# Three constants on a semaphore of their own, and a row sum moved behind the filter network

### What is the reference?

```python
def hyena_filters(L, w1, b1, w2, b2, w3, b3, w4, freq):
    ...
    z = jnp.concatenate([t, jnp.cos(f * w), -jnp.sin(f * w)], axis=-1)   # (2048, 33)
    h = jnp.sin(fr * (z @ w1.astype(f32) + b1.astype(f32)))
    h = jnp.sin(fr * (h @ w2.astype(f32) + b2.astype(f32)))
    h = jnp.sin(fr * (h @ w3.astype(f32) + b3.astype(f32)))
    h = h @ w4.astype(f32)
    ...

def spatial_gating(z, ln_g, ln_b, w_s, b_s):
    ...
    v = layer_norm(v, ln_g, ln_b)
    ...
    v = jnp.einsum('gpq,bnqgc->bnpgc', w_s, v) + b_s.T[:, :, None]
    return u * v.reshape(B, L, SGU_WIDTH)
```

### Which lines change?

The transfers of feat, mlp_w and cols are taken out of the twelve and issued first, ahead of GpSimd's memsets, on the semaphore mlp_in. The network waits for that one. The row sum, with the wait for the other nine constants and for the memsets, comes behind the network on TensorE and VectorE; ScalarE waits for these ahead of the third layer.

```diff
--- before.py
+++ after.py
@@ -118,7 +118,7 @@
 
 def setup_order():
 
-    order = [("rowsum",)] + [("mlp", l, c) for l in range(3) for c in range(4)]
+    order = [("mlp", l, c) for l in range(3) for c in range(4)] + [("rowsum",)]
     for t in range(19):
         if 1 <= t:
             order += [("turn", t - 1, h) for h in range(2)]
@@ -128,7 +128,7 @@
     return {what: n for n, what in enumerate(order)}
 
 
-CONSTS = "ident cols w_spatial w_router w4 dft_h feat g1_row mg_row mlp_w bs_row hy_bias".split()
+CONSTS = "ident w_spatial w_router w4 dft_h g1_row mg_row bs_row hy_bias".split()
 
 
 
@@ -355,6 +355,7 @@
 
     s.consts_loaded = sem("consts_loaded")
     s.zeros_ready = sem("zeros_ready")
+    s.mlp_in = sem("mlp_in")
     s.hi_ready = sem("hi_ready")
     s.w_ready = sem("w_ready")
     s.block_done = sem("block_done")
@@ -580,6 +581,9 @@
 def pool_program(nc, pool, b, s, d, t, out):
 
     m_of = setup_order()
+    for name, buffer in (("feat", b.feat), ("mlp_w", b.mlp_w), ("cols", b.cols)):
+        src = t["c_" + name]
+        pool.dma_start(buffer[0:src.shape[0]], src).then_inc(s.mlp_in, 16)
     pool.memset(b.k3[64:128, 0, :], 0.0).then_inc(s.zeros_ready, 1)
     pool.wait_ge(s.zeros_ready, 1)
     pool.memset(b.k3[0:64, 1, :], 0.0).then_inc(s.zeros_ready, 1)
@@ -587,7 +591,7 @@
     pool.memset(b.ones, 1.0).then_inc(s.zeros_ready, 1)
     pool.wait_ge(s.zeros_ready, 3)
     pool.memset(b.halo, 0.0).then_inc(s.zeros_ready, 1)
-    tables = [b.ident, b.cols, b.w_spatial, b.w_router, b.w4, b.dft_h, b.feat, b.g1_row, b.mg_row, b.mlp_w, b.bs_row, b.hy_bias]
+    tables = [b.ident, b.w_spatial, b.w_router, b.w4, b.dft_h, b.g1_row, b.mg_row, b.bs_row, b.hy_bias]
     for name, buffer in zip(CONSTS, tables, strict=True):
         src = t["c_" + name]
         pool.dma_start(buffer[0:src.shape[0]], src).then_inc(s.consts_loaded, 16)
@@ -850,11 +854,7 @@
             pe.wait_ge(s.main_free, n - 3)
         return b.main[n % 4]
 
-    pe.wait_ge(s.consts_loaded, 16 * len(CONSTS))
-    pe.wait_ge(s.zeros_ready, 4)
-
-    pe.matmul(main_bank(0), b.ones, b.w_spatial.rearrange("p g c -> p (g c)"), start=True, stop=True).then_inc(s.main_full, 1)
-
+    pe.wait_ge(s.mlp_in, 48)
     for l in range(3):
         for c in range(4):
             m = main_bank(m_of[("mlp", l, c)])
@@ -862,6 +862,9 @@
                 pe.wait_ge(s.sin_done, 4 * (l - 1) + c + 1)
             src = [b.feat[0:66], b.h_one, b.feat][l][:, c * CH:(c + 1) * CH]
             pe.matmul(m, b.mlp_w[0:66 if l == 0 else P, l, :], src, start=True, stop=True).then_inc(s.main_full, 1)
+    pe.wait_ge(s.consts_loaded, 16 * len(CONSTS))
+    pe.wait_ge(s.zeros_ready, 4)
+    pe.matmul(main_bank(m_of[("rowsum",)]), b.ones, b.w_spatial.rearrange("p g c -> p (g c)"), start=True, stop=True).then_inc(s.main_full, 1)
     pe.wait_ge(s.k3_ready, 1)
     k3 = b.k3.rearrange("p s (j k) -> p s j k", k=T2)
     for n in range(19):
@@ -1213,11 +1216,10 @@
 
     for _ in range(AHEAD):
         split_hi()
-    act.wait_ge(s.consts_loaded, 16 * len(CONSTS))
-    act.wait_ge(s.zeros_ready, 4)
-    n_sin = 0
-    links = 0
     for l in range(3):
+        if l == 2:
+            act.wait_ge(s.consts_loaded, 16 * len(CONSTS))
+            act.wait_ge(s.zeros_ready, 4)
         for c in range(4):
             act.wait_ge(s.arg_ready, 4 * l + c + 1)
             cols = slice(c * CH, (c + 1) * CH)
@@ -1547,17 +1549,7 @@
 
     for _ in range(AHEAD):
         split_lo()
-    dve.wait_ge(s.consts_loaded, 16 * len(CONSTS))
-    dve.wait_ge(s.zeros_ready, 4)
-
-    dve.wait_ge(s.main_full, 1)
-    for g in range(GRP):
-        ins = dve.scalar_tensor_tensor(out=b.spatial_bias[:, g, :], in0=b.main[0][:, g * P:(g + 1) * P],
-                                       scalar=b.cols[:, COL_SGU_B + g:COL_SGU_B + g + 1], in1=b.bs_row[:, g, :],
-                                       op0=ALU.mult, op1=ALU.add)
-        if g < GRP - 1:
-            done(ins)
-    ins.then_inc(s.main_free, 1)
+    dve.wait_ge(s.mlp_in, 48)
     for l in range(3):
         for c in range(4):
 
@@ -1576,6 +1568,17 @@
             dve.tensor_scalar(b.reduced[:, c % 2, :], b.arg, float(np.float32(np.pi)) , -float(np.float32(np.pi)), ALU.min, ALU.max
                               ).then_inc(s.arg_ready, 1)
             dve.wait_ge(s.arg_ready, i + 1)
+    dve.wait_ge(s.consts_loaded, 16 * len(CONSTS))
+    dve.wait_ge(s.zeros_ready, 4)
+    n = m_of[("rowsum",)]
+    dve.wait_ge(s.main_full, n + 1)
+    for g in range(GRP):
+        ins = dve.scalar_tensor_tensor(out=b.spatial_bias[:, g, :], in0=b.main[n % 4][:, g * P:(g + 1) * P],
+                                       scalar=b.cols[:, COL_SGU_B + g:COL_SGU_B + g + 1], in1=b.bs_row[:, g, :],
+                                       op0=ALU.mult, op1=ALU.add)
+        if g < GRP - 1:
+            done(ins)
+    ins.then_inc(s.main_free, 1)
     dve.wait_ge(s.sin_done, 12)
     dve.memset(b.k3[64:128, 1, 0:1], 0.0).then_inc(s.k3_ready, 1)
     for n in range(19):
```

### What does the profiler show before the change?

One profiled execution on the slowest core, in us unless ns is written; L12 is line 12 of the kernel. 1 busy time (PEld: TensorE's weight loads), 2 busy tenths in 40 slices (PEclk: granted clock), 3 DMA queues, 4 the chain that ended last, 5 costly groups with the idle time before them and its releaser, 6 DMA issues.

```text
span 3631.3 us, 48590 instructions
## 1 busy us (share of the span) xinstructions
PE 3212.5 (88%) x16957; PEld 2591.7 (71%) x16958; DVE 1849.4 (51%) x2593; ACT 1360.6 (37%) x1946; POOL 282.2 (8%) x400
## 2 busy tenths in 40 slices
PE   4659999999578869999999999538999999999997
PEld 1347777777322658878788888317999999999996
DVE  6336565665312233533433434465666666666774
ACT  3333333333234122322322323314444544454654
POOL 1100100000000010010100100100100000010021
PEclk7879999999669679999999999768999999999998
DMA  3652324232376452342442523604666666667885
GB/s 118 233 211 86 133 96 139 90 129 97 108 232 193 165 203 94 125 170 93 148 142 93 198 98 107 256 23 153 205 210 211 200 213 213 197 203 236 301 298 183
DMA packets 162038, 599.42 MB, mean 165 GB/s; under 512 B 18990, under 2 KB 19566, under 8 KB 156574
## 3 DMA queue, kind: packets, MB, share of 16 engines
q1 hardware_dynamic: 114352, 406.26, 32.9%
q0 software_dynamic: 47568, 191.59, 16.3%
HBM read 495.01 MB, written 104.86 MB: 165 GB/s over the span
## 4 chain that ended last, share of the span: by engine, by line
PE 72%; DMA 10%; DVE 8%; issue 6%; ACT 3%; POOL 1%; POOLq 0%; SPq 0%; ACTq 0%; DVEq 0%
PE psum L843 21%; PE psum L845 21%; PE psum L844 21%; DMA fft_c<-in_fft_tables_dram 2%; DMA hT_scratch<-h_stage 2%; PE psum L1192 2%; DMA acc_scratch<-x_res 1%; PE psum L1172 1%; PE psum L1180 1%; DMA piece<-br_scratch 1%; PE psum L1186 1%; PE psum L1033 1%; ACT w_hi L1208 1%; DMA decay<-in_decay_dram 1%; DVE small L1697 1%
## 5 line engine op out<-in xcount | busy, mean ns | idle before, releaser
L1541 DVE TENSOR_TENSOR w_lo<-w_raw,w_hi 128x1024 fp32r<-128x1024 f32 x664 | 811.7, 1224 | 722.6 <-ACT w_hi L1208 702.9
L1208 ACT ACTIVATE w_hi<-w_raw 128x1024 fp32r<-128x1024 f32 x664 | 698.1, 1053 | 376.4 <-PE psum L845 349.8
L843 PE MATMUL psum<-h_lo,w_hi 128*128 128x512 f32 x1408 | 561.3, 399 | 43.2 <-DVE h_lo L1942 27.6
L843 PE MATMUL psum<-xin_lo,w_hi 128*128 128x256 f32 x2048 | 582.5, 284 | 9.5 <-DVE w_lo L1541 7.9
L845 PE MATMUL psum<-xin_hi,w_lo 128*128 128x256 f32 x2048 | 581.8, 284 | 0.0
L844 PE MATMUL psum<-xin_hi,w_hi 128*128 128x256 f32 x2048 | 579.0, 283 | 0.0
L844 PE MATMUL psum<-h_hi,w_hi 128*128 128x512 f32 x1408 | 557.6, 396 | 0.0
L845 PE MATMUL psum<-h_hi,w_lo 128*128 128x512 f32 x1408 | 557.5, 396 | 0.0
L843 PEld LDWEIGHTS psum<-xin_lo,w_hi 128*128 128x128 f32 x2048 | 389.0, 190 | 10.8 <-DVE w_lo L1541 8.1
L844 PEld LDWEIGHTS psum<-xin_hi,w_hi 128*128 128x128 f32 x2048 | 388.8, 190 | 0.6
L845 PEld LDWEIGHTS psum<-xin_hi,w_lo 128*128 128x128 f32 x2048 | 387.6, 189 | 0.0
(11 more groups left out here) (318 smaller groups left out, 4336.8 us busy)
## 6 DMA issues: line engine op xcount, KB each, us to landing
w_raw<-in_moe_blocks_dram SPq DMA_DIRECT2D x380, 512.0 KB, 4.2
w_raw<-in_p_blocks_dram SPq DMA_DIRECT2D x260, 512.0 KB, 3.5
piece<-br_scratch POOLq DMA_DIRECT2D x30, 512.0 KB, 6.0
hT_scratch<-h_stage POOLq DMA_DIRECT2D x5, 2048.0 KB, 13.9
h_raw<-hT_scratch POOLq DMA_DIRECT2D x20, 512.0 KB, 6.7
piece<-hT_scratch POOLq DMA_DIRECT2D x20, 512.0 KB, 9.2
x_in<-in_x_dram POOLq DMA_DIRECT2D x16, 512.0 KB, 5.4
decay<-in_decay_dram POOLq DMA_DIRECT2D x8, 1024.0 KB, 9.8
```

Source lines behind the costliest of these rows:

```text
L843: pe.matmul(o, a[0], c[1], start=first, stop=False)
L1208: act.activation(b.whi[slot], b.raw[slot], ACT.Copy).then_inc(s.hi_ready, 1)
L1541: dve.tensor_tensor(b.wlo[slot], b.raw[slot], b.whi[slot].bitcast(F32), ALU.subtract).then_inc(s.w_ready, 1)
```

### What were the times without the change?

| | us |
|---|---|
| median of three runs | 3632.22 |
| the profiled execution, its own time | 3632.92 |
| its span in the trace | 3631.3 |
| TensorE (PE) busy | 3212.5 (88%) |
| VectorE (DVE) busy | 1849.4 (51%) |
| ScalarE (ACT) busy | 1360.6 (37%) |
| mean granted clock of TensorE | 0.931 of full speed |

### What was predicted before the run?

A chain of single waits bounds the start, then VectorE the network. First arg 17.2 us earlier, less 0.3 us for bias rows, is about 17 us: 3632.2 - 17 = 3615 us, range 3609 to 3621 us.

### What happened to the run time?

Change in run time: -0.4%.

Measured: 3619.01 us, the median of six runs (3615.03 to 3625.59), against 3634.23 us for the kernel before in the six runs that are compared with it (3629.22 to 3637.26). The ratio is 0.996, with a 95% interval of 0.9947 to 0.9973: the kernel is faster, by 10 to 19 us, with 14.5 us (0.4% of 3634) in the middle.

What follows compares the result with a forecast made beforehand.

Steps and rivals of the forecast that it cites:

- a chain of single waits: Kernel start: nothing but three weight splits runs until the last constant, hy_bias, lands; TensorE starts at 23.84 us, first arg 27.66.
- the network shifts as a block: Filter network: its twelve VectorE rounds of about 3.68 us stay as they are and start 17.2 us earlier.
- The row sum: Ahead of the network: 2.08 us row sum and 1.51 us bias rows leave; beside the last sines these cost about 0.3 us.
- The landing of the three constants: Kernel start: feat, mlp_w and cols (762 KB), issued first, land at 6 to 9 us; first arg near 10.5 us.
- three weight splits of VectorE: Ahead of the network on VectorE: the splits, which ended at 9.4 us, may end near 10 us with the transfers shared.
- the decay tables: Setup behind the network: first rows and decay tables are in by 26 us, so the whole rest should shift.
- the stages behind keep the lead: After the setup: every later step waits on another engine or a transfer it triggers, so the rest shifts about 17 us.
- The strongest way to no gain: Later stages take the gain back and the kernel ends at about 3630 us; chance of landing within 0.2%: 0.05.
- its two causes: Behind the network: shifted decay and hT transfers (14.19 us of waiting for one) meet other traffic, or TensorE's granted clock lies lower.

### Why was the prediction right, and which term was mis-sized?

The forecast was faster, to 3615 us, with a range of 3609 to 3621 us. Measured were 3619.0 us and, in another batch, 3620.3 us, against 3634.2 and 3632.5 us before. The direction and the cause held, and both times lie inside the range. The gain came 2 to 5 us smaller than the 17 us forecast (15.2 and 12.1 us by the medians).

**The main cause.** The filter network's first VectorE operation starts when the network's constants have landed, no longer when the last of twelve constants has: at 13.29 us instead of 27.66 us. It takes two parts together. With the three constants on their own semaphore but in their old place (mlp_w tenth), the first operation started at 24.15 us and the kernel took 3631.2 us against 3632.5 us. With the three issued first but all twelve on one semaphore, it started at 23.78 us and the kernel took 3629.1 us against 3632.3 us (ratio of the runs 0.9997, with a 95% interval of 0.9987 to 1.0006). With both, the ratio was 0.9960 and, in another batch, 0.9965. All these kernels had the row sum behind the network. No run left it in front with the three constants first. As the program reads, TensorE would then wait for the spatial weights, and VectorE for the bias row, ahead of the network, so the early start needs that move too; what it would cost to leave it out is not measured.

**That a chain of single waits holds the start, and the network shifts as a block.** Right. The network is twelve rounds of work on VectorE. From the start of its first operation to that of its last it is 43.7 us before and 43.8 us after, and its output k3 was released at 59.10 us instead of 73.26 us, a shift of 14.2 us for 14.4 us at the network's start.

**The row sum.** Forecast: 2.1 us on TensorE and 1.5 us on VectorE (the bias rows that it makes for the spatial gate) leave the front of the chain, and the bias rows, beside the last two sines, cost 0.3 us there. Right on the second part: 0.17 us (1.60 us from the end of the network's last VectorE operation to k3, against 1.43 us). On the first part its share of the 14.4 us is small: with the row sum moved alone the first operation came 3.2 us earlier, of which 1.6 us belong to a sooner landing of the last constant. The other 1.6 us are less than 2.1 + 1.5, as the bias rows had run beside the network's first product. That kernel took 3634.2 us against 3632.5 us, a ratio of 1.0003 (0.9994 to 1.0013).

**The landing of the three constants: the mis-sized term.** The three are feat (528 KB), mlp_w (192 KB) and cols (42 KB). The prediction put the time at which they have landed at 6 to 9 us, from the 3.0 and 3.1 us that two small transfers, cols one of them, took before, and the first operation near 10.5 us. They had landed at 11.1 us, and the operation came at 13.29 us, 2.8 us later than forecast. cols took 8.2 us to land. The 3.0 us were read from a moment at which only 64 KB stood ahead of it in GpSimd's queue; now 720 KB do. The same trace of before had 9.1 us for feat, the largest of the three, and it took 8.1 us now. SyncE's weight blocks were in flight too. In the first 5 us the weight queue moved 0.99 MB and the constants' queue nothing. With the blocks held back until the constants had landed, the constants' first packets came at about 2.9 us, cols took 4.6 us, and the first operation started at 9.74 us. So holding the blocks back brought the start forward by 3.6 us, which is more than the whole miss of 2.8 us: about 2 us ahead of the first packet, and 1.5 us behind it, while both queues moved. The run with the blocks held back had no weight splits in this stretch either. In the changed kernel they started at 4.58 us at the earliest, so they do not explain why nothing moved from 2.9 us on; for the second part blocks and splits were not tried apart. That kernel was no faster than the changed one (3621.5 us, a ratio of 0.9967), as its three weight splits, 3.7 us, then stood inside the network. That issuing ahead of the memsets matters little fits this: with the memsets first again, the three transfers were issued 3.5 us later and landed 1.2 us later, and the kernel took 3619.3 us (also 0.9967). The Trainium skill, page "DMA: Bandwidth & Descriptors", section "Queues, rings and completion order", states that each DMA engine takes turns between the queues it has work for. From about 5 us on the trace agrees that both are served (0.78 MB of constants and 1.15 MB of blocks between 5.0 and 11.1 us). Before that only one of the two moved anything. Why the constants' first packet came only then, no run here shows.

The same step had the three weight splits of VectorE end near 10 us. They ended at 12.93 us: the third block's split could start on ScalarE only at 10.61 us, 3.5 us later than before. With the memsets first, the constants moved only from 7.4 us on, that split started at 7.12 us and the three of VectorE ended at 9.4 us, so it was the constants, moving earlier, that held the block up. This did not set the start, as TensorE's first product ended 0.3 us later still. But with the splits ahead of the network on VectorE, an earlier landing alone would have won no more than about 0.3 us; the forecast of 10.5 us needed both terms, and both came about 3 us late. The prediction also had the decay tables in by 26 us; 0.70 MB of GpSimd's transfers still moved after 27 us before the change. That cost nothing, as their first reader started at 75.6 us.

**That the stages behind keep the lead.** Right in the main. The lead was 14.2 us at 1,775 us. At 3,540 us it was 9.9 us; what took the 4.3 us between is not shown. In the profiled execution it was 7.3 us at the end: the last expert's wait for a store of output rows was 15.0 us instead of 11.6 us, and TensorE's wait behind it 12.6 us instead of 7.9 us. In a second profiled execution of the same kernel these were 11.6 and 7.9 us, and the medians show 15.2 and 12.1 us of gain. The strongest way to no gain, that the later stages take it all back, did not happen, and neither of its two causes showed. VectorE's waits for decay transfers were 12.3 us before and 12.2 us after (0 to 300 us), ScalarE's for hT transfers 58.5 and 58.3 us, and TensorE's mean granted clock was 0.76 before and 0.82 after in 55 to 140 us and 0.94 in both behind 300 us.

**What stays open.** The three kernels whose k3 came 3.0, 3.4 and 3.8 us earlier were 1.1 us slower, 2.9 us faster and 1.1 us faster by their ratios, and those whose k3 came 14 us earlier, or 13.0 us with the memsets first, were 12 to 14.5 us faster. So one or two us of a setup lead may be given back behind. The late store wait is one place where an execution lost some of it (12.1 us of TensorE's wait also in the kernel with the memsets first), but the intervals, plus or minus 3 to 5 us, are too wide to settle how often.

### What carries over to other kernels?

A count that many transfers share makes every reader wait for the last one, so give the readers of the first few their own semaphore and put those transfers at the front of the queue: with the row sum out of the way in each case, either alone brought 1 to 3 us here, not told apart from nothing, and both together 12 to 15 us. Price the landing of a transfer by all that is in flight on every queue when it is issued, not by what the same transfer took at another moment. Where another queue is busy from the start, being issued a little earlier wins less than it seems: 3.5 us of issue were worth 1.2 us of landing here. And look for the second wait just behind the one that you remove, here the weight splits 0.3 us behind the landing and the first product.

### What did the runs show of the hardware?

- The software queue (GpSimd's) got its first packets later while the hardware queue (SyncE's) had weight blocks in flight. feat, issued at 1.56 us, had its first packets at about 5 us with four weight blocks of 512 KB issued from 1.0 us on, and at about 2.9 us without them. In the kernel before, and with the memsets first, GpSimd's first issue stood at 5.0 and 5.1 us beside the blocks, and its queue first moved at about 7.4 us. GpSimd's issues themselves cost the same 0.59 to 0.72 us in both of the first two.
- Without any other traffic, 762 KB in three transfers took 5.9 us from the first issue at 1.56 us to the last landing at 7.5 us. Of these, 1.4 us passed before the first packet, and the packets moved from 2.9 to 6.7 us, at about 200 GB/s (762 KB in 3.8 us), half of the 400 GB/s that the DMA engines reached a few us later.
- The same constants in the same order landed at different times in different executions: hy_bias, issued at 11.1 us in both, after 12.7 us in the kernel before and after 11.1 us with only the row sum moved (one profiled execution each).
- TensorE's mean granted clock between 26 and 55 us was 0.91 in one profiled execution of the changed kernel and 0.56 in another, and k3 was released at 59.1 and 59.0 us: VectorE sets the pace of the network, and TensorE's clock did not move its end.
